# Rotated attention products paired in 64 rows each, with the rotated keys scaled by GpSimd

### What does this kernel compute?

```python
q, k = rms_norm(q, q_norm_g), rms_norm(k, k_norm_g)     # 128 plain + 64 rotated elements
q = concat([q[..., :128], apply_rope(q[..., 128:], pos)])
k = concat([k[..., :128], apply_rope(k[..., 128:], pos)])  # k's rotated part is the same before the norm for all heads
s = einsum('bhqd,bhkd->bhqk', q_block, k) * 192 ** -0.5    # blocks of 128 queries
o = einsum('bhqk,bhkd->bhqd', softmax(s), v)
```

### What was edited?

A pair of neighbouring query tiles of one head is now scored together. The rotated queries of every other tile are stored with the two heads' rows exchanged, and the rotated keys of both heads are stored in both halves of the rows, so that the two tiles' rotated products use 64 rows each, one the lower and one the upper half, in chunks of 256 columns in alternation. GpSimd scales the rotated keys in two operations where ScalarE took twelve. Scores are issued in pairs at even units, behind the projections; the pairs issued at units 6 and 8 stand ahead of the turns. A pair waits for one more exponential than a unit did. ScalarE stores two query batches one unit earlier.

```diff
--- before.py
+++ after.py
@@ -820,12 +820,17 @@
         s_zg = sem("last_z_added_or_gated")
         s_act = k.s_act
         s_vec = k.s_vec
-        s_pool = sem("mla_pool_step")
+        s_pool = s_kr = sem("mla_pool_step_second_is_rotated_k")
+        POOL_STEPS = 7
 
         wq_d = a["w_q_b"][0].rearrange("(p k) n -> p k n", k=4)
         wkv_d = a["w_kv_b"][0].rearrange("(p k) n -> p k n", k=2)
         cos2, sin2 = bcast(k.rope[:, :, 0, :], 2, 2), bcast(k.rope[:, :, 1, :], 2, 2)
         score_bank = lambda n: (0, 1, 7)[n % 3]
+
+
+        ROWS = (slice(0, ROPE), slice(ROPE, P))
+        CHUNK = 256
         turn_bank = lambda i, b: 5 + b % 2 if i else (5, 6, 0, 1)[b % 4]
 
         with nc.Block() as block:
@@ -882,8 +887,10 @@
                         pe.wait_ge(s_tv, 6 * i + b - 5)
                     elif i:
                         pe.wait_ge(s_ta, 6 * i + b - 5)
-                    if b in (4, 6, 8):
-                        pe.wait_ge(s_kn, 3 * i + b // 2 - 1)
+                    if b in (4, 6):
+                        pe.wait_ge(s_kn, 2 * i + b // 2 - 1)
+                    elif b == 8:
+                        pe.wait_ge(s_kr, POOL_STEPS * i + 2)
                     elif b == 10:
                         pe.wait_ge(s_qr, i + 1)
                     for j in range(3):
@@ -895,17 +902,26 @@
                     last.then_inc(s_tp, 1)
 
                 def scores(n):
+
+
                     i, (h, s, t) = n // NU, units[n % NU]
                     c0, S = SEGS[s][0] * P, (SEGS[s][1] - SEGS[s][0]) * P
-                    bank, x = score_bank(n), i % 2
+                    x = i % 2
                     if n % NU == 0:
                         pe.wait_ge(s_ta, 6 * (i + 1))
                         pe.wait_ge(s_tv, 6 * (i + 1))
-                    if n >= 3:
-                        pe.wait_ge(s_ex, n - 2)
-                    nc.tensor.matmul(ps[:, bank, 0:S], qT[:, x, h, t * P:(t + 1) * P], kT[:, x, h, c0:c0 + S], start=True, stop=False)
-                    nc.tensor.matmul(ps[:, bank, 0:S], qrT[:, x, t * P:(t + 1) * P], krT[:, h, c0:c0 + S],
-                                     start=False, stop=True).then_inc(s_sc, 1)
+                    if n >= 2:
+                        pe.wait_ge(s_ex, n - 1)
+                    for o in range(2):
+                        nc.tensor.matmul(ps[:, score_bank(n + o), 0:S], qT[:, x, h, (t + o) * P:(t + o + 1) * P], kT[:, x, h, c0:c0 + S],
+                                         start=True, stop=False)
+                    for at in range(0, S, CHUNK):
+                        for o in range(2):
+                            rows = ROWS[h ^ o]
+                            last = nc.tensor.matmul(ps[:, score_bank(n + o), at:at + CHUNK], qrT[rows, x, (t + o) * P:(t + o + 1) * P],
+                                                    krT[rows, h, c0 + at:c0 + at + CHUNK], start=False, stop=(at + CHUNK == S))
+                            if at + CHUNK == S:
+                                last.then_inc(s_sc, 1)
 
                 def probs_t(n):
                     h, s, t = units[n % NU]
@@ -965,11 +981,9 @@
                 scores(0)
                 for n in range(N):
                     i, u = divmod(n, NU)
-                    if u == 0:
-                        scores(n + 1)
-                        if n:
-                            values(n - 1)
-                    if u < NU - 2:
+                    if u == 0 and n:
+                        values(n - 1)
+                    if i + 1 < HP and u in (6, 8):
                         scores(n + 2)
                     if i + 1 == HP:
                         first_qkv(3 * u, 3 * u + 3)
@@ -980,6 +994,8 @@
                         transposes(i + 1, 2 * u - 9)
                     elif i + 2 < HP:
                         project(i + 2, 0)
+                    if u % 2 == 0 and u < NU - 2 and (u < 6 or i + 1 == HP):
+                        scores(n + 2)
                     if u == NU - 1 and i + 1 < HP:
                         scores(n + 1)
                     probs_t(n)
@@ -993,8 +1009,6 @@
             def _(dve):
                 st = Steps(dve, s_vec, k.vec_steps)
                 st.done(nc.vector.memset(eps_sb[:], EPS))
-                st.done(nc.vector.memset(krT[ROPE:P, 0, :], 0.0))
-                st.done(nc.vector.memset(krT[0:ROPE, 1, :], 0.0))
 
                 def copy_raw(i, t):
                     if i and t == 0:
@@ -1021,7 +1035,12 @@
                     dve.wait_ge(s_tp, i * NB + b + 1)
                     cols = slice(3 * half * P, 3 * half * P + 3 * P)
                     if kind == "qr":
-                        nc.vector.tensor_copy(qrT[:, i % 2, cols], ps[:, turn_bank(i, b), 0:3 * P]).then_inc(s_tv, 1)
+                        by_tile = lambda v: v.rearrange("p (t q) -> p t q", q=P)
+                        turned, stored = by_tile(ps[:, turn_bank(i, b), 0:3 * P]), by_tile(qrT[:, i % 2, cols])
+                        same, other = (slice(0, 3, 2), slice(1, 2)) if half == 0 else (slice(1, 2), slice(0, 3, 2))
+                        for src, dst in (ROWS, reversed(ROWS)):
+                            nc.vector.tensor_copy(stored[dst, other], turned[src, other])
+                        nc.vector.tensor_copy(stored[:, same], turned[:, same]).then_inc(s_tv, 1)
                     else:
                         nc.vector.tensor_scalar(kT[:, i % 2, h, cols], ps[:, turn_bank(i, b), 0:3 * P], gcol[:, 1:2], None, ALU.mult).then_inc(s_tv, 1)
 
@@ -1110,13 +1129,17 @@
                     pool.wait_ge(s_sq, i * NT + NT)
                     qr = qraw[:, :, :, NOPE:]
                     st.done(nc.gpsimd.tensor_tensor(qr, qr, bcast(bcast(gain[:, 0, NOPE:], 1, 2), 1, NT), ALU.mult))
+                    pool.wait_ge(s_rs, i + 1)
+                    if i:
+                        pool.wait_ge(s_tp, NB * i)
+                    for h in range(2):
+                        last = nc.gpsimd.tensor_tensor(krot[:, :, h, :], kg[:], bcast(rs[:, i % 2, 2 + h, :], 2, ROPE), ALU.mult)
+                    st.done(last)
                     st.settle()
                     lo, hi = qr[..., 0:HALF], qr[..., HALF:]
                     st.done(nc.gpsimd.tensor_tensor(tmp[:, 0], lo, cos2, ALU.mult))
                     st.done(nc.gpsimd.tensor_tensor(tmp[:, 1], hi, sin2, ALU.mult))
                     st.settle()
-                    if i:
-                        pool.wait_ge(s_tp, NB * i)
                     st.done(nc.gpsimd.tensor_tensor(qrot[..., 0:HALF], tmp[:, 0], tmp[:, 1], ALU.subtract))
                     st.settle()
                     st.done(nc.gpsimd.tensor_tensor(tmp[:, 0], hi, cos2, ALU.mult))
@@ -1159,12 +1182,6 @@
                         ins = nc.scalar.activation(kraw[:, t, h, :], kraw[:, t, h, :], ACT.Copy, scale=rs[:, i % 2, 2 + h, t:t + 1])
                     ins.then_inc(s_kn, 1)
 
-                def norm_rotated(i):
-                    for t in range(NT):
-                        for h in range(2):
-                            ins = nc.scalar.activation(krot[:, t, h, :], kg[:, t, :], ACT.Copy, scale=rs[:, i % 2, 2 + h, t:t + 1])
-                    ins.then_inc(s_kn, 1)
-
                 def store(i, b):
                     kind, h, half = BATCHES[b]
                     act.wait_ge(s_tp, i * NB + b + 1)
@@ -1174,8 +1191,10 @@
                     else:
                         if i:
                             act.wait_ge(s_sc, NU * i)
-                        nc.scalar.copy(krT[0:ROPE, 0, cols], ps[0:ROPE, turn_bank(i, b), 0:3 * P])
-                        nc.scalar.copy(krT[ROPE:P, 1, cols], ps[ROPE:P, turn_bank(i, b), 0:3 * P]).then_inc(s_ta, 1)
+                        for head, src in enumerate(ROWS):
+                            for dst in ROWS:
+                                last = nc.scalar.copy(krT[dst, head, cols], ps[src, turn_bank(i, b), 0:3 * P])
+                        last.then_inc(s_ta, 1)
 
                 def exponent(n):
                     i, (h, s, t) = n // NU, units[n % NU]
@@ -1200,7 +1219,6 @@
                 rms(0)
                 norm_k(0, 0)
                 norm_k(0, 1)
-                norm_rotated(0)
                 act.preload_act_table_set("silu_and_others")
                 for m in range(3):
                     act.wait_ge(s_zg, m + 1)
@@ -1215,9 +1233,9 @@
                     i, u = divmod(n, NU)
                     if n < N:
                         exponent(n)
-                    if i + 1 < HP and u in (6, 7):
-                        store(i + 1, 2 * u - 12)
-                        store(i + 1, 2 * u - 11)
+                    if i + 1 < HP and u == 6:
+                        store(i + 1, 0)
+                        store(i + 1, 1)
                     if i + 1 < HP and u == 10:
                         store(i + 1, 8)
                         store(i + 1, 9)
@@ -1228,11 +1246,11 @@
                             square(i + 1, u)
                         if u == 6:
                             rms(i + 1)
```

(4 more changed lines are left out.)

### Where does the old version spend its time?

The page is one execution under the profiler, slowest core; times in us unless marked ns, Lnnn a source line. Parts: engine busy times, 40 slices in busy tenths (PEclk is TensorE's granted clock), DMA queues, the critical chain, the costliest instruction groups (busy, mean ns, idle before and its releaser), DMA issues. The chain is left out here.

```text
span 2785.8 us, 53411 instructions
## 1 busy us (share of the span) xinstructions
PE 2682.4 (96%) x18775; PEld 1308.2 (47%) x18775; DVE 980.8 (35%) x2129; ACT 626.1 (22%) x1878; POOL 592.9 (21%) x969
## 2 busy tenths in 40 slices
PE   8999999999999999999898999999999999999997
PEld 4544455555666676576564455333333322222222
DVE  2145454432275375375665235311111111111100
ACT  4110265521322322423410111311111111111100
POOL 1445111101431531422610000211111111211111
PEclk9999999999999999999899999999999999999999
DMA  7664200021112211210527448799999999999996
GB/s 255 218 224 141 75 31 31 12 74 61 41 52 69 71 30 62 76 32 24 186 77 286 151 141 341 311 419 403 412 412 412 412 412 412 408 404 410 412 412 244
DMA packets 170290, 602.60 MB, mean 216 GB/s; under 512 B 16527, under 2 KB 81895, under 8 KB 116455
## 3 DMA queue, kind: packets, MB, share of 16 engines
q1 hardware_dynamic: 163175, 587.08, 54.1%
q0 software_dynamic: 6912, 12.59, 2.6%
HBM read 553.65 MB, written 45.98 MB: 215 GB/s over the span
## 5 line engine op out<-in xcount | busy, mean ns | idle before, releaser
L2802 PE MATMUL psum<-x,wbuf 128*32 128x512 f32 x3024 | 331.9, 592 | 7.0 <-DMA x<-in_w_up 6.8
L2802 PE MATMUL psum<-wbuf 128*32 128x512 f32 x2976 | 327.3, 595 | 7.4 <-DMA wbuf<-in_w_up 4.3
L1471 PE MATMUL psum<-xT,wbuf 128*128 128x512 f32 x720 | 333.4, 601 | 0.3 <-PEq L831 0.3
L718 POOL COPY wbuf<-xT 128x16 f32 x533 | 114.5, 215 | 746.8 <-issue 431.6
L2802 PEld LDWEIGHTS psum<-x,wbuf 128*32 128x32 f32 x3024 | 100.5, 110 | 232.6 <-issue 215.4
L2802 PEld LDWEIGHTS psum<-wbuf 128*32 128x32 f32 x2976 | 98.1, 110 | 232.3 <-issue 212.8
L718 DVE COPY wbuf<-xT 128x16 f32 x500 | 95.7, 193 | 303.9 <-issue 302.7
L1471 PEld LDWEIGHTS psum<-xT,wbuf 128*128 128x128 f32 x720 | 130.6, 190 | 127.8 <-issue 122.2
L2819 PE MATMUL psum<-x,hT 128*32 128x512 f32 x1584 | 172.9, 592 | 0.0
L1474 PE MATMUL psum<-xT,wbuf 128*128 128x256 f32 x736 | 167.1, 381 | 0.0
L718 ACT COPY wbuf<-xT 128x16 f32 x503 | 111.5, 222 | 241.7 <-issue 239.1
(11 more groups left out here) (334 smaller groups left out, 3369.1 us busy)
## 6 DMA issues: line engine op xcount, KB each, us to landing
x<-in_w_down SPq DMA_DIRECT2D x66, 1024.0 KB, 18.3
wbuf<-in_w_gate SPq DMA_DIRECT2D x65, 1024.0 KB, 15.8
wbuf<-in_w_up SPq DMA_DIRECT2D x65, 1024.0 KB, 22.8
x<-in_w_gate SPq DMA_DIRECT2D x63, 1024.0 KB, 14.9
x<-in_w_up SPq DMA_DIRECT2D x63, 1024.0 KB, 22.4
wbuf<-in_w_down SPq DMA_DIRECT2D x62, 1024.0 KB, 17.1
wbuf<-in_w_in SPq DMA_DIRECT2D x16, 2048.0 KB, 8.7
wbuf<-weight_sums SPq DMA_DIRECT2D x16, 2048.0 KB, 9.3
```

What stands on the lines that cost most here:

```text
L718: last = copy(k.xeT[:, half, :, t:t + 1], k.mixT[:, :, cols][:, :, bass.ds(r, 1)])
L1471: last = nc.tensor.matmul(ps[:, b, 0:SS_], wg[:, m % 2, d, h * P:(h + 1) * P], k.xT[:, d, SP_:T], start=(d == 0), stop=(d == KD - 1))
L2802: last = nc.tensor.matmul(ps[32 * j:32 * j + 32, g, :].rearrange("p (x c r) -> p x c r", x=2, r=32), xeT[:, half, q, 32 * g:32 * g + 32], ...
```

### How long did it take before?

| what | value |
|---|---|
| median of three runs | 2790.41 us |
| profiled execution: its own time, its span | 2787.57 us, 2785.8 us |
| TensorE busy over the span | 2682.4 us, 96% |
| VectorE, ScalarE, GpSimd busy | 980.8, 626.1, 592.9 us |
| 364 to 424 us (first pair): TensorE busy | 57.98 of 60 us |
| 424 to 484 us (second pair) | 56.66 of 60 us |
| 484 to 546 us (third pair) | 59.41 of 62 us |
| 546 to 600 us (last pair) | 52.00 of 54 us |

### Did it help?

The kernel now needs 0.89% more time.

The changed kernel takes 2814.94 us (median of four runs, 2813.89 to 2819.18) against 2790.31 us for the kernel before: slower by 0.89% (ratio 1.0089, 95% interval 1.0075 to 1.0103). The profiled execution has a span of 2813.0 us against 2785.8 us. TensorE's mean granted clock fell from 0.990 to 0.982 over the span, and most of the fall lies in the attention.

A forecast was written before the change was run, and what follows sets the result against it. The prediction took TensorE to bound the attention; 12 + 1.5 + 1.5 us saved less 6.5 us given back made about 8 us less, so 2782.5 us, between 2776 and 2790.5.

The forecast's parts named there:

- The remaining terms of its sum: Attention and its start: 12 us from rotated products, 1.5 us at the start, 1.5 us from issuing scores after the projections.
- TensorE time saved here should reach the end: Attention, about 364 to 600 us: TensorE, busy 226.0 of 236 us, bounds it, and later work cannot start before it.
- The rotated products save 12 us: Attention scores: paired half-row products take 5 slots where 8 (512 columns), 3 where 4 (256); about 12 us less.
- Scores behind the projections win 1 to 2 us: Attention: issuing scores after the projections shortens TensorE's waits for the probabilities by 1 to 2 us.
- The longer copies expose about 1.5 us per head pair: Late turns in attention: longer key and query copies expose about 1.5 us in three head pairs; 6 to 7 us back.
- The start gains 1.5 us, the rest eaten by longer stores: Before attention's scores: ScalarE loses 2.96 us of key scaling ahead of stores TensorE idled 3.84 us for; 1.5 us gained.
- The other side, 2795 us if the row halves do not overlap: Attention: without overlap the half-row passes save nothing and longer copies stay exposed; about 2795 us; slower given 0.09.

### Why was the prediction wrong?

The prediction was 2782.5 us, about 8 us less; measured were 2814.94 us against 2790.31. The main cause is the longer copies of the turned rotated keys, four of 0.47 us per batch on ScalarE where there were two. TensorE waits for them twice at the end of each head pair, 1.4 us each time instead of 0.3 to 0.4, and while it waits there or right behind it its granted clock falls from 1.00 to 0.5. The kernel before with nothing but the longer copies takes 2812.5 us (ratio 1.0079, 1.0062 to 1.0096). The change with the copies shortened again, which leaves out the rotated part of every other query tile, takes ratio 1.0017 where the change has 1.0089. In both runs the query copies on VectorE (three where there was one) go along with the key copies. They are not separated, but in the change TensorE's waits for query copies grew by 0.4 us and those for key copies by 6.3.

The same in windows of TensorE from the first turn to the end of the attention: the kernel before, the kernel after, the kernel before with the longer copies alone, the changed kernel with short copies (length, busy us, count, granted clock, DMA share, GB/s):

```profile
348.80:602.20 253.40, 237.97 (x866) 0.99 0.07 23
```

```profile
347.30:623.90 276.60, 246.25 (x930) 0.93 0.06 21
```

```profile
349.30:620.90 271.60, 247.57 (x866) 0.95 0.06 22
```

```profile
351.40:604.90 253.50, 231.32 (x929) 0.99 0.07 23
```

So the longer copies cost 18 us here by themselves and 23 us as part of the change, where the prediction gave back 6 to 7 us for them. That is the term that failed: it took a wait to cost its own length, at a clock that stays. The remaining terms of its sum, 15 us saved, failed as well: with short copies the stretch is as long as before. The waits that the paired scores brought, 8.8 us, stood at nothing in the sum.

From the first score product to the end of the attention the profiles add up as follows. The busy time at full clock is taken from the changed kernel with short copies, which has the same products: 222.1 us, less 1.7 us for 3.4 us at half clock.

| from first score to the end of the attention | us |
|---|---|
| it begins earlier (364.1 to 361.7) | -2.4 |
| TensorE's busy time at full clock, 227.3 to 220.4 | -6.9 |
| TensorE's idle time, 10.8 to 26.8 | +16.0 |
| lower clock, 235.4 - 220.4 | +15.0 |
| its end moves from 602.2 to 623.9 | +21.7 |

Point by point:

- **"TensorE time saved here should reach the end".** The stretch was read rightly as bound by TensorE. But the sum counted TensorE's time at one clock, and this is the step that failed. The waits for key copies grew by 6.3 us (2.2 to 8.5), and the clock that fell behind them cost 15.0 us more. With the waits filled by products that nothing reads the clock stayed at 1.00 and the time fell from ratio 1.0089 to 1.0035, about 15 us, which agrees.
- **The rotated products save 12 us.** About right, for a wrong reason. A pair of 512-column units takes 2.87 us where two took 3.44, a 256-column pair 1.59 where two took 1.74; 16 x 0.57 + 8 x 0.15 is 10.3 us. The reason given was that the two passes of a product must follow each other, so that a pair needs five slots of 0.21 us where it took eight. The loads of the trace show that the overlap is whole, so four slots do; what takes the rest is a fixed price of about 0.29 us for going from full-row to half-row products and back (last section). TensorE's busy time shows only 6.9 us less. Of the difference 1.6 us come with the paired order (228.9 us busy with the paired order and full-row products, 227.3 before); the other 1.8 us stay open.
- **Scores behind the projections win 1 to 2 us.** The waits for probabilities did shrink, 7.8 to 5.8 us, but 2.0 us of waits for the values came in their place. And the score pairs that are issued ahead of the turns of units 6 and 8 (a unit is one head and one tile of 128 queries) were not priced at all. They wait for the exponential of the unit at which they are issued, 1.70 and 1.35 us (once 1.00) in each of three head pairs, 8.8 us in all where there was no such wait. With the paired order and GpSimd's scaling, but full-row products and short copies, the kernel takes ratio 1.0030, about 8 us more, with the clock at 1.00, so this term alone would have taken the forecast gain away.
- **The longer copies expose about 1.5 us per head pair.** They exposed 2.1 us (6.3 over three). The size was nearly right; the clock behind it was missing.
- **The start gains 1.5 us, the rest eaten by longer stores.** From the first turn to the first score product the change takes 14.4 us where the kernel before takes 15.2, a gain of 0.8 us; the other 1.6 us of the 2.4 in the table were there when the first turn began. With the scaling off ScalarE, TensorE's wait for the first stores fell from 3.84 to 0.60 us, and a wait of 2.92 us for the key copies came behind it, where 0.76 us for a query copy stood before. With GpSimd's scaling and short copies the same stretch takes 10.8 us, so the longer stores ate 3.6 us of 4.4.
- **The other side, 2795 us if the row halves do not overlap.** The halves do overlap; the kernel ended on the slower side for another reason.

Of the 27.2 us between the two profiled executions, 5.5 lie behind the attention, where the instructions are the same. In the other six kernels measured this part was 1.1 to 8.7 us longer than in the profile of the kernel before, with and without the longer copies, so it does not belong to them. Single executions of the kernel before lie between 2787.0 and 2796.6 us, and the profiled one (2787.57 us) is near the lower end; where the 5.5 us come from stays open.

### What carries over to other kernels?

In a stretch that TensorE bounds, price what a change does to TensorE's waits, and then look at where those waits come together: a few waits of 1.4 us close to each other cost twice and more what they last, because the products behind them ran at half clock. (In the kernel before with the longer copies alone 7.2 us more idle time, from the first score product to the end of the attention, went with 7.9 us more busy time in the same products.) A change that shortens products at the price of longer stores needs a place for the stores where nothing waits for them. No run here found one: with the key copies shared between ScalarE and VectorE the kernel took ratio 1.0090, as the change did, because VectorE then served other waits later. A copy count is to be read at the place where an engine waits for it, not by its engine's busy share (ScalarE was busy less than half of this stretch). Score products put ahead of other work are only free if the wait they carry is over by then; look up the exponential's end in the timeline.

### What did the runs show of the hardware?

Products in the two row halves overlap wholly, but half-row products do not mix freely with full-row ones. Weight loads in the timeline of the kernel after, around a pair of 512-column units:

```profile
408.94 0.19 PEld L916 LDWEIGHTS psum<-wbuf 128*128 128x128 f32 x1 [0.24 <-issue]
409.88 0.73 PEld L921 LDWEIGHTS psum<-krT,qrT 64*128 64x128 f32 x8 [0.76 <-issue]
410.95 0.64 PEld L901 LDWEIGHTS psum<-square,kraw 128*128 128x128 f32 x6 [0.33 <-issue]
```

And in the kernel with half-row products but the order of before, around one unit of 512 columns:

```profile
410.67 0.73 PEld L919 LDWEIGHTS psum<-krT,qrT 64*128 64x128 f32 x4 [0.76 <-issue]
411.73 0.64 PEld L901 LDWEIGHTS psum<-square,kraw 128*128 128x128 f32 x6 [0.33 <-issue]
```

Eight passes of two tiles take the same 0.73 us of loads, and the same 1.06 to 1.07 us from the first load to the next full-row load, as four passes of one tile. But the first half-row load starts 0.76 us after the load before it has ended, where loads of equal rows have 0.24; at 409.88 us the full-row product before it (409.36 us, 0.59 us long) is about over. So one unpaired unit takes 2.01 us (409.72 to 411.73 us) where a full-row unit took 1.72, 0.29 us more. The paired change pays the same once per pair: 2.87 us (581.78 to 584.65 us, where no wait stands), where 1.72 for the plain products and half of 1.72 for the rotated ones would be 2.58.

The Trainium skill, page "TensorEngine Tiling (Array Packing)", section "Tiling Modes", says that changing the tiling mode drains TensorE; the 0.76 us gap and the longer unpaired unit agree with it.

The clock did not follow the sum of idle time, nor a single wait. In the kernel after, the 1.70 us wait of the scores at unit 6 stands in three head pairs, and the clock falls behind it in one. The paired order with full-row products and short copies idles 19.9 of 248.8 us with the clock at 1.00 throughout. The kernel before with the longer copies idles 18.1 of 253.2 us, and its clock falls at the end of every head pair, where the key, query and probability waits lie within some 15 us. The Trainium skill, page "TensorE: Matmul & The Clock Gate", section "Part 1: The HAM clock gate", says that the clock follows how busy the array has been recently; the place of the falls agrees.
